# A hybrid Fourier and attention encoder layer: input released by its transposes, norm scales stored in long runs, folds a pair sooner, weight transfers moved

### What is the reference?

```python
proj = einsum('bsd,de->bse', x, w_in)          # q, k, v: 24 heads of 64; u_f: 512; two gates: 1024 each
for g, (window, dilation) in enumerate(((128, 1), (512, 4), (2048, 16))):   # 8 heads each
    o, lse = dilated_window_attention(q_g, k_g, v_g, bias_g, window, dilation)
attn = sum(softmax(stack(lses)) * stack(outs))  # over the three groups
y_attn = attn @ w_attn_out
y_four = real(fft2(u_f per 128-channel group, axes=(positions, channels))) @ w_fourier_out
mix = (sigmoid(gate_a) * y_attn + sigmoid(gate_f) * y_four) @ w_out
h = layer_norm(ALPHA * x + mix, ln1_g, ln1_b)
ff = square(relu(h @ w_up + b_up)) @ w_down + b_down
out = layer_norm(ALPHA * h + ff, ln2_g, ln2_b)
```

### What was edited?

Ten edits, in the order of the program.

1. SP's list begins with four constants and then x tiles; `g2b`, `b2b` and the stores of `row_s` come behind x tile 15. A new input `row1` (8 partitions by 3 rows of 128) is loaded behind x tile 3; VectorE computes scale and shift in it, and the stores write runs of 512 bytes. VectorE waits for `row1` ahead of its load stage.
2. `v_tile` follows the transposes three tiles behind (`XLEAD`) instead of one.
3. The Fourier weights are made one block per x tile, tiles 8 to 15.
4. POOL's loads of the load stage wait for transposes: `wft` for tile 2, `wqk`, `tab` and `wqk` for tile 6, the second `wv` for tile 15.
5. The casts of the attention stage are seven, at other pairs: one in pair 1, two each in 2 and 3, one each in 6 and 9 (behind product 5 of the pp before). The merge has ten.
6. Folds 0 to 2 are made in steps 1 to 3 of k = 10, fold i+3 in step i of k = 11. Before, 0 and 1 were in step 0 of k = 11.
7. `wfo` and three quarters of `wao` are loaded when the last multiplication of k = 10 is done, the rest of `wao` behind that of k = 11.
8. The second `wg` load and the casts of the merge wait for the last `rbc` transfer.
9. In the MLP, `wdn` loads stand in groups 1, 3, 5 and 7 of the up half (and in group 0 of the first pass) instead of 0 to 4.
10. The first `wdn` load of the next pass stands ahead of the stores.

The diff, cut to its core:

```diff
+XLEAD = 3
...
         for s in range(NSEQ):
-            for tt in range(16):
-                x_tile(s, tt)
-                if tt >= 1:
-                    for _ in v_tile(s, 0, tt - 1):
+            for tt in range(16 + XLEAD):
+                if tt < 16:
+                    x_tile(s, tt)
+                if tt >= XLEAD:
+                    for _ in v_tile(s, 0, tt - XLEAD):
                         pass
-                if s == 0 and tt == 6:
-                    fourier_weight()
-            for _ in v_tile(s, 0, 15):
-                pass
+                if s == 0 and 8 <= tt < 16:
+                    fourier_weight(tt - 8)
...
-                if k == 11:
-                    if i == 0:
-                        fold(s, 0)
-                    if i < 7:
-                        fold(s, i + 1)
+                if k == 10 and i > 0:
+                    fold(s, i - 1)
+                if k == 11 and i < 5:
+                    fold(s, i + 3)
...
-                dve.wait_ge(pv.sem, pv.at((s, 10, 3, 1)))
+                dve.wait_ge(pv.sem, pv.at((s, 9, 7, 0)))
...
-        dve.tensor_scalar(out=pvec[:, 16:32], in0=pvec[:, 0:16], scalar1=ALPHA, scalar2=None,
+        dve.wait_ge(row1_in.sem, row1_in.at(0))
+        dve.tensor_scalar(out=row1[:, 0:2, :], in0=row1[:, 0:2, :], scalar1=ALPHA, scalar2=None,
...
             load_wv(s, 0)
+            pool.wait_ge(xtr.sem, xtr.at((s, 2, 1)))
+            if s == 0:
+                pool.dma_start(out=wft, in_=wft_d).then_inc(wft_in.sem, wft_in.tick(0, 16))
+            pool.wait_ge(xtr.sem, xtr.at((s, 6, 1)))
             load_wqk(s, 0)
             pool.dma_start(out=tab, in_=tab_d).then_inc(tab_in.sem, tab_in.tick(s, 16))
+            load_wqk(s, 1)
+            pool.wait_ge(xtr.sem, xtr.at((s, 15, 1)))
             load_wv(s, 1)
...
-                if 1 <= k < 9:
+                for _ in range((0, 1, 2, 2)[k] if k < 4 else 1 if k in (6, 9) else 0):
+                    if k in (6, 9):
+                        pool.wait_ge(d_attn.sem, d_attn.at((s, k // 3 - 2, 5)))
                     cast_weight()
...
-            pool.wait_ge(pv.sem, pv.at((s,) + LAST_PV))
-            pool.dma_start(out=wao, in_=wao_d).then_inc(wao_in.sem, wao_in.tick(s, 16))
+            pool.wait_ge(d_mul.sem, d_mul.at((s, 10, 3, 1)))
             pool.dma_start(out=wfo, in_=wfo_d).then_inc(wfo_in.sem, wfo_in.tick(s, 16))
+            pool.dma_start(out=wao[:, 0:3], in_=wao_d[:, 0:3]).then_inc(wao_in.sem, wao_in.tick((s, 0), 16))
             load_wg(s, 0)
+            pool.wait_ge(d_mul.sem, d_mul.at((s, 11, 7, 1)))
+            pool.dma_start(out=wao[:, 3:4], in_=wao_d[:, 3:4]).then_inc(wao_in.sem, wao_in.tick((s, 1), 16))
+            pool.wait_ge(rden_in[3].sem, rden_in[3].at((s, 3, 3)))
...
-                    if fg < 5:
-                        load_wdn(s, 8 * tq + fg)
+                    if fg % 2 == 1:
+                        load_wdn(s, 8 * tq + fg // 2 + 1)
+                    elif tq == 0 and fg == 0:
+                        load_wdn(s, 0)
...
                 for c in range(5, 8):
                     load_wdn(s, 8 * tq + c)
+                if tq < 3:
+                    load_wdn(s, 8 * tq + 8)
                 for sub in range(4):
                     store(s, 4 * tq + sub)
...
             for tt in range(16):
                 load_x(s, tt)
+                if s == 0 and tt == 3:
+                    sp.dma_start(out=row1, in_=row1_d).then_inc(row1_in.sem, row1_in.tick(0, 16))
+            if s == 0:
+                sp.wait_ge(d_set.sem, d_set.at("c1"))
+                for n in range(2):
+                    sp.dma_start(out=row_s[:, n * D:(n + 1) * D].rearrange("o (c p) -> (o c) p", p=128),
+                                 in_=row1[:, n, :]).then_inc(row_out.sem, row_out.tick(n, 16))
+                for o, d in ((g2b, g2b_d), (b2b, b2b_d)):
+                    sp.dma_start(out=o, in_=d).then_inc(cst_in[5].sem, cst_in[5].tick(0, 16))
```

More of the change, by code:

```diff
@@ L189, in emit @@
     wft = at("wft", 50624, BF16, [4, D])
+    row1 = at("row1", 58816, F32, [3, 128], parts=8)
     wv = at("wv", 67008, BF16, [2, 8, 512])
@@ L624, in proj_out, with fourier_weight @@
                  0.125 if which == 0 else None)
+        def fourier_weight(dc):
+            for gp in range(2):
+                key = (dc, gp)
+                act.wait_ge(wfc_mm.sem, wfc_mm.at(key))
+                v = bank[place[("wfc",) + key]][:, 0:258].rearrange("p (j n) -> p j n", j=2)
+                act.activation(out=wfc[:, dc, gp * 128:gp * 128 + 128].rearrange("p (j n) -> p j n", j=2),
+                               in_=v[:, :, 0:64], func=AF.Copy)
+                act.activation(out=wfc[:, dc, 256 + gp * 2:258 + gp * 2].unsqueeze(2),
+                               in_=v[:, :, 64:65], func=AF.Copy)
+                copy(wfc[:, dc, 260 + gp * 128:260 + gp * 128 + 128].rearrange("p (j n) -> p j n", j=2),
+                     v[:, :, 65:129], a_wfc, key)
@@ new lines, in load_stage @@
+            for tt in range(16 + XLEAD):
+                if tt < 16:
+                    key = (s, tt, 0)
+                    act.wait_ge(xtr.sem, xtr.at(key))
+                    copy(xT[:, 0:4, tt * 128:(tt + 1) * 128],
+                         bank[place[("x",) + key]][:, :].rearrange("p (j t) -> p j t", j=4), a_x, key)
+                if tt >= XLEAD and on_act((tt - XLEAD,)):
+                    v_out(s, 0, tt - XLEAD)
+                if s == 0 and 8 <= tt < 16:
+                    fourier_weight(tt - 8)
@@ L1097, in o_out @@
             z = row[:, tt % NROW, 512:1024]
+            if s == 0 and tt == 0:
+                pool.wait_ge(cst_in[5].sem, cst_in[5].at(0))
             pool.wait_ge(a_o.sem, a_o.at((s, tt)))
@@ L1129, in gpsimd_program @@
                 cast_weight()
+            cast_weight()
             cast_weight()
@@ L1370, in host_inputs @@
     pvec_parts = [pp(g1), pp(b1), None, None, pp(np.asarray(b_down, f32)[0]), pp(np.asarray(b_up, f32)[0])]
-    shared = dict(wqk=wqk, wv=wv, wft=wft, alt=alt, wg=wg, wao=wao, wfo=wfo, wout=wout, wup=wup, wdn=wdn, tab=tab, dft=dft,
+    row1 = np.ascontiguousarray(np.stack([v.reshape(8, 128) for v in (g1, b1, np.asarray(b_down, f32)[0])], axis=1))
+    shared = dict(row1=row1, wqk=wqk, wv=wv, wft=wft, alt=alt, wg=wg, wao=wao, wfo=wfo, wout=wout, wup=wup, wdn=wdn, tab=tab, dft=dft,
                   ccsc=ccsc, c1024=c1024, identf=identf,
```

88 lines of the change are left out of this document (30 added, 58 removed).

### What did one profiled run look like?

The page is one execution under the profiler, slowest core; times in us unless marked ns, Lnnn a source line. Parts: engine busy times, 40 slices in busy tenths (PEclk is TensorE's granted clock), DMA queues, the critical chain, the costliest instruction groups (busy, mean ns, idle before and its releaser), DMA issues.

```text
span 2385.3 us, 33114 instructions; the slowest of 8 cores (2355.6 to 2385.3 us)
## 1 busy us (share of the span) xinstructions
PE 2145.2 (90%) x11282; PEld 1053.1 (44%) x11282; DVE 1069.2 (45%) x1841; ACT 737.2 (31%) x1306; POOL 320.8 (13%) x266
## 2 busy tenths in 40 slices
PE   0799899879979999999958999988998899999997
PEld 0545445434434444444424555553444444444443
DVE  0223566544344545454232237774344455454533
ACT  0354555312222132222203445542222322222220
POOL 0000000000030503223020000000000332230402
PEclk9999999989989999999978999999999999999999
DMA  9544571554645162633437102225113425435152
GB/s 131 140 56 51 77 96 36 130 119 80 89 140 213 60 258 71 221 133 132 151 108 179 18 10 46 46 82 142 28 27 124 178 88 206 147 124 201 65 201 82
DMA packets 55876, 267.48 MB, mean 112 GB/s; under 512 B 10322, under 2 KB 10450, under 8 KB 35804
## 3 DMA queue, kind: packets, MB, share of 16 engines
q1 hardware_dynamic: 42116, 209.26, 25.0%
q0 software_dynamic: 13600, 56.10, 16.3%
HBM read 304.36 MB, written 35.92 MB: 143 GB/s over the span
## 4 chain that ended last, share of the span: by engine, by line
PE 79%; DMA 8%; DVE 5%; another core or an unknown queue 3%; issue 2%; POOL 1%; ACT 1%; SPq 0%; DVEq 0%; POOLq 0%; ACTq 0%
PE bank L527 17%; PE bank L522 15%; PE bank L330 13%; PE bank L476 9%; PE bank L318 7%; PE bank L487 5%; PE bank L497 4%; DMA wup<-wup_s 3%; PE bank L411 2%; PE bank L387 2%; DMA rbc<-rden_s 2%; PE bank L303 1%; DVE st L946 1%; PE bank L508 1%
## 5 line engine op out<-in xcount | busy, mean ns | idle before, releaser
L522 PE MATMUL bank<-h1T,wup 128*128 128x512 bf16 x2048 | 459.4, 387 | 27.3 <-DMA wup<-wup_s 23.4
L527 PE MATMUL bank<-wdn,hidT 128*128 128x512 bf16 x2048 | 447.2, 379 | 0.0
L330 PE MATMUL bank<-xT,wqk 128*128 128x512 bf16 x1536 | 359.6, 382 | 0.0
L522 PEld LDWEIGHTS bank<-h1T,wup 128*128 128x128 bf16 x2048 | 202.6, 99 | 283.0 <-issue 53.8
L1018 DVE TENSOR_SCALAR rr<-bank,pvec 128x512 f32<-128x512 f32 x256 | 191.0, 750 | 267.8 <-PE bank L522 266.3
L527 PEld LDWEIGHTS bank<-wdn,hidT 128*128 128x128 bf16 x2048 | 200.4, 98 | 236.2
L748 ACT ACTIVATE hidT<-rr 128x512 bf16<-128x512 f32 x256 | 161.3, 630 | 308.0 <-DVE rr L1018 307.6
L476 PE MATMUL bank<-xT,wg 128*128 128x512 bf16 x1024 | 234.4, 382 | 23.2 <-DVE attnT L855 23.2
L330 PEld LDWEIGHTS bank<-xT,wqk 128*128 128x128 bf16 x1536 | 141.9, 98 | 175.5 <-issue 19.5
L823 DVE TENSOR_TENSOR acc<-bank,acc 65x512 f32<-65x512 f32 (+2 forms) x154 | 128.8, 871 | 141.2 <-PE bank L411 140.7
L318 PE MATMUL bank<-wv,xT 128*128 128x512 bf16 x768 | 180.7, 386 | 6.5 <-DMA wv<-wv 6.2
(11 more groups left out here) (93 smaller groups left out, 1867.1 us busy)
## 6 DMA issues: line engine op xcount, KB each, us to landing
wup<-wup_s SPq DMA_DIRECT2D x64, 1024.0 KB, 5.9
wdn<-wdn_s SPq DMA_DIRECT2D x64, 1024.0 KB, 7.6
xs<-x SPq DMA_DIRECT2D x32, 512.0 KB, 5.0
row<-x SPq DMA_DIRECT2D x32, 512.0 KB, 7.1
out<-row SPq DMA_DIRECT2D x32, 512.0 KB, 2.7
wqk<-wqk POOLq DMA_DIRECT2D x24, 512.0 KB, 6.4
wup_s<-wup POOLq DMA_DIRECT2D x8, 1024.0 KB, 16.1
rbc<-rden_s SPq DMA_DIRECT2D x32, 256.0 KB, 4.8
```

Of the source, the lines that this page charges most:

```text
L330: ins = pe.matmul(bk[:, :], wqk[:, k % 2, which, dc, :], xT[:, dc, cs512(tq)], start=dc == 0, stop=dc == 7)
L522: ins = pe.matmul(bk[:, :], wup[:, n % 2, dc, j * 128:(j + 1) * 128], h1T[:, dc, :], start=dc == 0, stop=dc == 7)
L527: return pe.matmul(bk[:, :], hidT[:, fc, sub * 128:(sub + 1) * 128], wdn[(8 * tq + 4 * half + fc // 8) % 5][:, fc % 8, :], start=fc == 0, ...
```

### What were the times without the change?

| | us |
|---|---|
| three runs | 2388.94, 2398.59, 2399.35; median 2398.59 |
| the profiled execution | 2386.85 |
| its span on the slowest core (7) | 2385.3; the cores lie between 2355.6 and 2385.3 |
| busy: TensorE, VectorE, ScalarE, GpSimd | 2145.2 (90%), 1069.2, 737.2, 320.8 |

### What was expected?

TensorE, busy 90% of the span, was taken as the bound, with waits mainly for input tiles (99.6 us). Terms -40.6 - 12 - 10 - 6 + 2 - 23 = -89.6 took 2386.85 to 2297, placed at 2300 us, range 2270 to 2332.

### Did it help?

New time over old: 0.9627, so faster.

The changed kernel took 2304.38 us, the median of four runs (2301.18 to 2308.86), against 2395.91 for the kernel before. The ratio on record is 0.9627, with a 95% interval of 0.9609 to 0.9644; the two medians alone give 0.9618. Ratios leave out executions in which the cores of a die took longer at a lower granted clock. Forecast were 2300, and 2270 to 2332. The profiled execution took 2308.86, for a span of 2307.3 on core 2.

What follows compares the result with a forecast made beforehand.

Steps and rivals of the forecast that it cites:

- Start of the first sequence: Load stage of sequence 1: x released from the stores and constants ahead of it, -40.6 us, ends -53 and -30.
- So the stage ends at 64 + 3 + 11 = 78 instead of 118.6: Load stage of sequence 1: 64 us without new waits, 3 for row1, 11 for the stall by tab.
- 13 us to land: Load stage of sequence 1: the time wft has to land for the Fourier weights at tiles 8 to 15.
- The forecast for the first tile, 16: Start of sequence 1: the first x tile lands at about 16 us instead of 70.8.
- alternating with x that is 8 x (1.73 + 0.22) = 15.6 us: Load stage: tab's 8 rows per engine take turns with x rows for 15.6 us, in which one x tile passes.
- The rival with 2278: Load stages: tab hardly holds x, the two stalls shrink from 11 to 2 us each, time 2278; chance 0.12.
- Start of the second sequence: Load stage of sequence 2: the stall by tab moves to tile 11, as long as before; +2 us, between -10 and +8.
- so the slowest falls by ... -12 us: Attention of sequence 1: moved casts end VectorE's waits for rbc, slowest core 2385.3 to 2373.3, -12 us, ends -5 and -16.
- Folds: Last pairs of attention: earlier folds shorten TensorE's wait; 5 us kept per sequence, -10 us, ends 0 and -16.6.
- Merge: Merge of sequence 1: earlier output weights -7, 1 lost at the nyq rows; -6 us, ends -3 and -8.
- MLP: Starts of MLP passes 2 to 4: one load less ahead of the up weight; -23 us, ends -12 and -28.
- the slower case: Down half of the eight MLP passes: TensorE waits for late down weights, 12 us each gives 2396, 14 gives 2412; chance 0.03.

Runs made afterwards that it cites:

- e8: Changed kernel with row1, g2b, b2b and the norm-scale stores ahead of x again, stores still in 512-byte runs; ratio to the kernel before 0.9612.
- e5: Changed kernel with the weight casts one in each of pairs 1 to 8 again, as before the change; ratio to the kernel before 0.9623.
- e4: Changed kernel with the folds in the last pair again, as before the change; ratio to the kernel before 0.9672.
- e12: Changed kernel with both the output-weight loads (with wg and the merge casts) and the folds as before the change; ratio to the kernel before 0.9651.
- e0: The changed kernel run once more with no edit; ratio to the kernel before 0.9594.
- e10: Changed kernel with wao, wfo, wg and the merge casts issued after the last product again, as before the change; ratio to the kernel before 0.9614.
- e2: Changed kernel with the constant pvec loaded behind the 16 x tiles of sequence 1 instead of ahead of them; ratio to the kernel before 0.9602.

### Why was the prediction right, and where it was not?

The sign and the size came out, 4.4 us below the measured median. By steps:

**Start of the first sequence: the mechanism right, its price too low.** The step that failed is "So the stage ends at 64 + 3 + 11 = 78 instead of 118.6": it ended at 86.9, the term was -31.7 instead of -40.6, near its own end of -30. The rows of core 2 say by what, against the terms of the sum: the first tile 1.1 early (14.88), the fourth tile and row1 2.7 (1.02 and 1.66) for 3, tab 13.9 for 11, 4.7 for x beside wft, which was only in the bound, and 3.0 that no wait holds, with the slow clock behind the two long waits, which was named without a price (86.88 less 14.88, less 47.75, less the four waits of 21.28). Together 9.1 over the 77.8 of the sum. wft was given "13 us to land" for itself, but not the turns that it takes from x.

The reading from which x was released needs a correction too. If each of 2048 pieces had waited for a packet of 1.73 us, the first tile would have come after 2048 / 16 x 1.73 = 221 us; it came after 55. The pieces took such turns only until POOL's loads had nearly landed, and then went at once, as the two stretches beside e8 show. The forecast for the first tile, 16, didn't hang on it.

**The turns.** "alternating with x that is 8 x (1.73 + 0.22) = 15.6 us" is what 81 rows to 81 and tab in pieces show; the three x tiles in flight beside tab landed 21.0 to 22.5 us after their issue on core 2, where 15 to 18 were forecast, for wqk's rows went ahead of tab's. The rival with 2278 falls. The Trainium skill (DMA: Bandwidth & Descriptors, Queues, rings and completion order) has an engine go round the queues by packets of some 9 to 17 descriptors; the trace agrees with the round, but a packet of either queue held one row here (18 KB and 4.1 KB), and the measurement decides.

**Start of the second sequence:** +2 forecast, -0.8 on the mean; on core 2 the waits were 5.1 and 14.6 against the 6.20 and 11.02 of the earlier trace rows.

**Attention: the size was off.** "so the slowest falls by ... -12 us" read the order of the cores from one execution. The cores that lose to rbc are others in e5 than in the kernel before, so the right measure is the mean. VectorE's wait for rbc is 6.9 us on the mean before (2.3 to 13.5 over eight cores), 1.5 after, and 6.3 in e5. The term measured 5 to 7 instead of 12: the first attention is 4.6 us longer in e5, and of the 12.2 that it gained in all, 6.9 are left without the 5.3 that the second attention gained, which has no casts.

**Folds:** -10 forecast; the second sequence shows -5.3, so 5 per sequence held. But the sum treated this edit and the output weights as independent; they are not (e4, e12). Undoing the folds costs 16 us in the stages, since early folds also cover the rbc that the output weights delay.

**Merge:** -6 forecast with 1 for nyq; -6.0 ahead of the merge and +1.0 in its gates on the means (+2.6 in e0, where TensorE waits up to 3.8 us for nyq). But by e10 the edit also costs the attention 0.6 to 1.9 per sequence, which was not in the sum, and is worth 3.6 in all.

**MLP:** -23 forecast, -25.6 on the means, -28.4 by undoing it. No core's TensorE waited for a down weight, so the slower case had nothing to stand on.

The terms as measured on the means, -32.9, -12.2, -6.0, +1.0, -25.6, -0.8, -5.3 and +0.5 for the second gates, sum to -81.3; the mean span fell by 81.1 (2372.5 to 2291.4) and the slowest by 78.0. Forecast were -89.6, from the profiled execution. Between the two profiled executions the time fell by 78.0 (2386.85 to 2308.86), between the medians by 91.5 (2395.91 to 2304.38): the one of before lay 9 us under its median, that of after 4.5 over. Against the profiled execution of after, the 2300 is 8.9 short and the 2297 of the sum 11.9; that 2300 lies 4.4 from the median is in part luck, since terms that were too large met a starting point below the median.

### What carries over to other kernels?

Look at the row lengths of both queues wherever a small or urgent transfer runs beside a large one: if the packet counts are equal, the urgent one pays a long row per turn of its own, and cutting the large one into short rows (18 KB to 2 KB) cost eight more issues here and gave back 10 to 11 us per load stage. The next cuts gave 3 us or nothing. When several edits free waits near each other, undo them in pairs as well: an edit may cover what another one costs. Where the time is that of the slowest of several cores, price an edit by the mean over the cores unless the same core is slow in every run.

### What was not expected?

Freeing SP's queue of what stands ahead of x did little so long as wv moved in rows of 8 KB: pvec ahead of x (e2) and even 1 MB of constants and a round trip through VectorE (e8) were nearly hidden, 0.3 and 4.7 us at the first tile. With rows of 2 KB the same pvec is worth 3.1 us there. And a row of POOL's queue costs by its length, 0.25 us for 2 KB, 0.96 for 8 KB and 1.74 for 18 KB, where a 4 KB row of SP's took 0.19.
